# A fused decoder block on eight cores: ScalarE's evictions, sigmoids and norm roots change places at three points, and four sums move by one group

## The chip, the cores and the metric

The kernel runs on all 8 cores of one Trainium2 chip, one program on each, with no traffic between them. The metric is the device time of the slowest core, in microseconds (us). Each core has a matrix engine (TensorE, PE in the rows), a vector engine (VectorE, DVE), an activation engine (ScalarE, ACT), GpSimd (POOL, which here only starts weight loads), and SyncE (SP, which starts the loads and stores of the activations). Each engine works through its own instruction list in order and waits on semaphores for the others.

## What is computed

```python
def reference(x, c, ...):                       # D_MODEL 1024, D_FF 2816, float32
    mod = c @ w_ada + b_ada                     # six vectors: sh1, sc1, gt1, sh2, sc2, gt2
    h = rmsnorm(x, g_pre_mix) * (1.0 + sc1) + sh1
    u_pool, u_x, u_b, u_c, z_a, z_b = split(h @ w_in)
    pg = causal_multiscale_pool(u_pool)         # windows of 2, 4, 8 and 16 tokens
    y_a = einsum('bsgc,gcd->bsgd', pg, w_pool) * pool_scale
    y_b = (u_b * causal_dwconv(u_c * u_x, conv_w, conv_b)) @ w_bout
    merged = sigmoid(z_a) * y_a + sigmoid(z_b) * y_b
    x = x + gt1 * rmsnorm(merged @ w_o, g_post_mix)
    h = rmsnorm(x, g_pre_ffn) * (1.0 + sc2) + sh2
    gate, val = split(causal_dwconv(h @ w_up, ffn_conv_w, ffn_conv_b))
    x = x + gt2 * rmsnorm((gelu(gate) * val) @ w_down, g_post_ffn)
```

## The kernel before

Each core takes 2048 tokens in two groups (`g` = 0 and 1) of 1024, with 17 tokens of halo ahead of each. Channels lie on the partitions (8 chunks `c` of 128), tokens on the free axis. A group's 1041 columns are cut into three output tiles (`n` = 0, 1, 2) of 357 or 342 columns. A matmul group is 8 matmuls of 342 or 357 columns (22 in down), accumulated in one of the eight PSUM banks.

The order on each engine is written out by hand, one block of code for each, and the same on every core. Three mechanisms tie the engines together.

- Banks: TensorE's group number i takes bank i mod 8 (`take`), so it waits until what read group i-8 is done: ScalarE's sigmoid for the projection ZB, VectorE's product for the group `bo`, the norm root for a sum `ss`, and so on. An eviction or a sigmoid that is late stops TensorE eight groups later.
- Norms: squares are written into the buffer `aH` (or `aQ`), a matmul group against a matrix of ones (`ones(which, g, n)`) sums them over the channels, and ScalarE takes the root (`rs`: Ln, then Exp, which need another activation table than the sigmoid). VectorE multiplies (`prenorm_x`, L893) into three small buffers `aT`, and ScalarE scales and shifts six of the eight chunks (`prenorm_h`, L584). `which` is 1 for the norm ahead of the mixer, 2 after the mixer, 3 ahead of the FFN, 4 after it.
- Weights: GpSimd keeps a ring of 13 slots filled. A load waits for the last group that reads the slot's earlier weights.

Three places matter here.

**The affine step** (group 0 only). The first projection is computed on an unshifted `h`, since the modulation vectors `mod` come late. Once `ada(0)` to `ada(3)` are there, `aH` is written again with scale and shift (ScalarE L717 for chunks 0 to 4, VectorE L1071 for 5 to 7), VectorE masks the halo of tile 0 (L916), and only then may TensorE start the projection ZA. ScalarE evicts the pool projection (`u_evac`, L600) in the same stretch. VectorE forms the window sums (L932) and may begin those of chunk 6 only when ScalarE's last affine instruction is done.

**The third output tile** of the mixer, in both groups. TensorE runs, for n = 2: `bo` and ZB in turn for each chunk, with a sum behind `bo` 0 and another behind ZB 3; then `up(0, 0)`, then eight `wo` groups, with `ones(3, g, 1)` behind `wo` 3, then up groups, with `ones(2, g, 2)` and `ones(3, g, 2)` between them. ScalarE has for this tile two norm roots, the six instructions of `prenorm_h`, six sigmoids of ZB (L617), `o_evac` (L654), `squares2` (L660, of the mixer's output) and `square3` (L667, of the new x). VectorE has the products and merges (L969, L972), `postnorm2` (L980, L984), its own squares (L997, L1003) and `prenorm_x`.

**The entry of down** in group 0. TensorE computes eight down groups up to row block 17, then their rest, once the last product of the FFN is there (`GB`). Then comes `ones(1, 1, 0)`, the sum for the first tile of the next group. Its squares (`squares1`, L595) are taken by ScalarE from x of group 1, which SyncE begins to load (`stream`, L1228, into part of `aS`) only when `GB` is reached. `evac4` empties the down groups: ScalarE (L674) where c + n is even, VectorE (L1008) where it is odd. The second load of x waits for the last `prenorm_x` of the first tile.

## Time and profile before

| | |
|---|---|
| median of 3 runs | 1054.77 us (1054.73 to 1055.72) |
| the profiled execution | 1054.34 us |
| its span, first to last instruction, on core 2 (the slowest) | 1052.8 us |
| the spans of the eight cores | 1046.5 to 1052.8 us |
| TensorE matmuls busy | 977.9 us, 93% |
| VectorE, ScalarE busy | 672.6 us (64%), 527.8 us (50%) |

The profile is of core 2. Read first how much of the span TensorE works, then whom it waits for when it does not, then the instructions of the three engines around each of those waits. A time such as 276.48 is counted in us from the start of the span.

### The profile page before, as it was taken

How to read it: one execution, taken by the hardware profiler on the slowest of the kernel's cores; microseconds unless marked ns; L12 is line 12 of the kernel's file. 1: busy time of each engine (PE TensorE's matmuls, PEld its weight loads, DVE VectorE, ACT ScalarE, POOL GpSimd, SP SyncE). 2: the span in 40 equal slices, each digit the busy share in tenths (PEclk: the TensorE clock that was granted, in tenths of full speed). 3: DMA queues.
4: the chain of work that ended last, by engine and by line, in shares of the span. 5: the costliest groups of instructions: out<-in, count | busy, mean ns of one | idle time of the engine just before them, and what ended most of it. 6: DMA issues, size and time to landing. Idle time of an engine off the chain costs nothing.

```text
span 1052.8 us, 19579 instructions; the slowest of 8 cores (1046.5 to 1052.8 us)
## 1 busy us (share of the span) xinstructions
PE 977.9 (93%) x6912; PEld 647.3 (61%) x6912; DVE 672.6 (64%) x989; ACT 527.8 (50%) x972; POOL 89.7 (9%) x175
## 2 busy tenths in 40 slices
PE   2779999999899999997999999999989999999994
PEld 1456666666556666664666666666655666666662
DVE  4677354535645898994269885453664599899246
ACT  3444222235466887873455322223546688786131
POOL 3110211100100111001010010000010000000000
PEclk9799999999999999998999999999999999999997
DMA  9997599811671864425679929540166183331214
GB/s 219 171 173 129 84 170 159 130 21 21 102 119 19 142 97 75 68 43 118 134 141 221 229 34 165 89 82 1 22 110 111 30 131 63 56 56 30 42 32 129
DMA packets 29391, 104.44 MB, mean 99 GB/s; under 512 B 3312, under 2 KB 6512, under 8 KB 27760
## 3 DMA queue, kind: packets, MB, share of 16 engines
q0 software_dynamic: 24336, 86.06, 49.8%
q1 hardware_dynamic: 4960, 17.12, 5.9%
q8 instruction: 58, 0.95, 0.4%
q14 instruction: 37, 0.30, 0.1%
HBM read 176.57 MB, written 8.39 MB: 176 GB/s over the span
## 4 chain that ended last, share of the span: by engine, by line
PE 84%; DVE 5%; issue 4%; DMA 3%; ACT 3%; POOL 0%; DVEq 0%; ACTq 0%; SPq 0%; POOLq 0%
PE ps L347 71%; PE ps L415 12%; DMA ring<-w_ada 3%; DVE aG L932 2%; DVE aS L980 1%; DMA aS<-xT 1%; ACT aH L717 1%; PE ps L355 1%; ACT aH L595 1%; ACT aH L667 0%; ACT aH L584 0%; DVE aG L1164 0%; ACT L617 0%; DVE aS L1032 0%; ACT aG L600 0%
## 5 line engine op out<-in xcount | busy, mean ns | idle before, releaser
L347 PE MATMUL ps<-aH,ring 128*128 128x342 bf16 (+1 forms) x4416 | 662.2, 310 | 21.6 <-ACT aS L617 9.5
L347 PEld LDWEIGHTS ps<-aH,ring 128*128 128x128 bf16 x4416 | 428.3, 97 | 240.5 <-issue 24.1
L415 PE MATMUL ps<-aG,ring 128*128 128x342 bf16 (+1 forms) x1056 | 154.9, 308 | 0.0
L415 PEld LDWEIGHTS ps<-aG,ring 128*128 128x128 bf16 x1056 | 103.0, 98 | 50.6
L347 PE MATMUL ps<-aG,ring 128*128 128x342 bf16 x768 | 123.0, 314 | 0.0
L347 PEld LDWEIGHTS ps<-aG,ring 128*128 128x128 bf16 x768 | 76.0, 99 | 40.2
L629 ACT ACTIVATE aS<-ps 128x342 f32<-128x342 f32 x156 | 62.6, 452 | 30.8 <-PE ps L347 30.6
L932 DVE TENSOR_TENSOR aG<-aG 128x1040 f32<-128x1040 f32 (+3 forms) x40 | 49.5, 1238 | 16.9 <-ACT aG L600 10.0
L347 PE MATMUL ps<-aH,ones 128*128 128x342 bf16 (+1 forms) x144 | 28.6, 350 | 33.7 <-ACT aH L595 16.2
L1102 DVE TENSOR_TENSOR aS<-ps,aS 128x342 f32<-128x342 f32 (+1 forms) x48 | 24.7, 516 | 54.0 <-PE ps L347 53.9
L617 ACT ACTIVATE aS<-ps 128x342 f32<-128x342 f32 x48 | 21.2, 456 | 75.1 <-PE ps L347 75.1
L980 DVE TENSOR_TENSOR aS<-aS,aT 128x342 f32<-128x342 f32 (+1 forms) x96 | 48.2, 510 | 14.5 <-ACT aT L574 14.5
L629 ACT ACTIVATE aG<-ps 128x342 f32<-128x342 f32 x108 | 44.3, 453 | 26.3 <-PE ps L347 25.7
L1008 DVE COPY aS<-ps 128x342 f32<-128x342 f32 (+1 forms) x24 | 12.3, 513 | 65.6 <-PE ps L415 65.6
L984 DVE SCALAR_TENSOR_TENSOR aX<-aS,der,aX 128x342 f32<-128x342 f32 (+1 forms) x96 | 53.7, 570 | 0.0
L751 ACT ACTIVATE aS<-ps 128x342 f32<-128x342 f32 (+1 forms) x48 | 21.9, 456 | 62.8 <-PE ps L347 62.8
L969 DVE TENSOR_TENSOR aS<-ps,aS 128x342 f32<-128x342 f32 x48 | 24.7, 514 | 40.0 <-PE ps L347 33.4
L756 ACT ACTIVATE aS<-aS,prm_s 128x1026 f32<-128x1026 f32 x16 | 19.9, 1242 | 59.3 <-DVE aS L1102 59.3
L1207 POOL DMA_DIRECT2D ring<-w_up x44 | 23.2, 528 | 292.8 <-PE ps L347 286.9
L1032 DVE SCALAR_TENSOR_TENSOR aS<-aS,prm_s 128x1024 f32<-128x1024 f32 x36 | 44.6, 1281 | 2.2 <-ACT aS L643 2.2
L1207 POOL DMA_DIRECT2D ring<-w_in x48 | 25.7, 544 | 226.3 <-PE ps L347 116.4
L1036 DVE SCALAR_TENSOR_TENSOR aS<-aS,prm_s 128x1024 f32<-128x1024 f32 x36 | 44.6, 1280 | 0.0
(88 smaller groups left out, 904.0 us busy)
## 6 DMA issues: line engine op xcount, KB each, us to landing
ring<-w_in POOLq DMA_DIRECT2D x48, 512.0 KB, 21.3
ring<-w_up POOLq DMA_DIRECT2D x44, 512.0 KB, 7.6
ring<-w_ada POOLq DMA_DIRECT2D x24, 512.0 KB, 21.9
ring<-w_down POOLq DMA_DIRECT2D x32, 352.0 KB, 5.1
yT<-aX SPq DMA_DIRECT2D x3, 1368.0 KB, 16.7
ring<-w_bout POOLq DMA_DIRECT2D x8, 512.0 KB, 11.8
ring<-w_o POOLq DMA_DIRECT2D x8, 512.0 KB, 7.4
aX<-xT POOLq DMA_DIRECT2D x2, 1368.0 KB, 15.5
```

Of the source, the lines that this page charges most:

```text
L347: m = e.matmul(ps[:, 0:cols], l, r, start=i == 0, stop=i == len(pairs) - 1)
L415: m = e.matmul(ps[:, 0:wide(n, XO)], wd(g, c, f), gb(f, n), start=f == 0, stop=f == NFF - 1)
L629: e.activation(part(RR[s][v], n, XM), bank("up", g, f, v, n)[:, 0:wide(n, XM)], AF.Copy).then_inc(*RE.on("up", g, f, v, n))
L751: e.activation(part(UX[c % 2], n, XV), bank("ux", g, c, n)[:, 0:wide(n, XV)], AF.Copy).then_inc(*UXE.on("ux", g, c, n))
L932: e.tensor_tensor(dst[:, lo:NT], src[:, lo:NT], src[:, lo - sh:NT - sh], ALU.add).then_inc(*PL.on(g, c, st))
L969: e.tensor_tensor(TMPB[i % 2][:, 0:w], bank("bo", g, n, c)[:, 0:w], SIGB[i % 4][:, 0:w], ALU.mult).then_inc(*BM.on("bo", g, n, c))
L980: e.tensor_tensor(ov(c), ov(c), rst[:, 0:w], ALU.mult).then_inc(*ON.on(which, g, n, c))
L984: e.scalar_tensor_tensor(x, ov(c - 1), der(scol + c - 1), x, ALU.mult, ALU.add).then_inc(*XR.on(which, g, n, c - 1))
L1032: e.scalar_tensor_tensor(a[:, :], r[:, 1:1 + NO], prm(C_FW + 44 + ch), a[:, :], ALU.mult, ALU.add).then_inc(*A1.on(g, f, v, 1))
L1036: e.scalar_tensor_tensor(a[:, :], r[:, 0:NO], prm(C_FW + ch), a[:, :], ALU.mult, ALU.add).then_inc(*A1.on(g, f, v))
L1102: e.tensor_tensor(part(VV[s], n, XV), bank("uc", g, c, n)[:, 0:wide(n, XV)], part(UX[s], n, XV), ALU.mult).then_inc(*VE.on("uc", g, c, n))
L1207: e.dma_start(out=RING[s][:, 0:cols], in_=dr[wname][b]).then_inc(*WL[s].on(tag, by=16))
```

## The change

On TensorE, `ada(0)` to `ada(3)` move behind all of the projection's chunk 5, and four kinds of sums move: `ones(3, g, 1)` from behind `wo` 3 to behind `wo` 4, `ones(3, g, 2)` behind one more up group, and `ones(1, 1, 0)` behind `down(2, 2)` and `down(3, 0)`. On ScalarE:

- at the affine step the four (before: five) affine instructions of a tile stand ahead of the tile's two evictions, and the wait for the window sums 4 and 5 stands behind the first four; VectorE takes chunk 4;
- at the third tile the sigmoid of ZB 2 comes first, and the root `rs(2, g, 1)` goes behind `prenorm_h`; `squares2` are taken together from `wo` 4 on, and `square3` stand alone before;
- at the entry of down four evictions go ahead of the eight squares, and root and `prenorm_h` come behind one more eviction. VectorE moves its `prenorm_x` to match.

```diff
 # TensorE
-                        if c >= 4:
-                            ada(2 * c - 8)
-                            ada(2 * c - 7)
+                    for j in range(4):
+                        ada(j)
...
-                        if n == 2 and c == 3:
+                        if n == 2 and c == 4:
                             ones(3, g, 1)
...
                 up(g, 1, 1)
+                up(g, 2, 1)
                 ones(3, g, 2)
-                for f in range(2, FP):
+                for f in range(3, FP):
                     up(g, f, 1)
...
-                if g + 1 < NG:
-                    ones(1, g + 1, 0)
                 down(g, 2, 2)
                 for c in range(3, NCH - TAILC):
                     for n in range(NTILE):
                         down(g, c, n)
+                        if g + 1 < NG and (c, n) == (3, 0):
+                            ones(1, g + 1, 0)
 # ScalarE
-                    e.wait_ge(*PGR.at(g, 4))
-                    e.wait_ge(*PGR.at(g, 5))
                     e.wait_ge(*DERS.at(0))
                     for n in range(NTILE):
+                        e.wait_ge(*FULL.at("p", g, NCH - 1, n))
+                        for c in range(4):
+                            a = e.activation(hv(c, n, 0), xrs(n, c), AF.Identity, bias=mod(c), scale=der(c))
+                        a.then_inc(*HA.on(1, g, n))
+                        if n == 0:
+                            e.wait_ge(*PGR.at(g, 4))
+                            e.wait_ge(*PGR.at(g, 5))
                         u_evac(g, 6, n)
                         u_evac(g, 7, n)
-                        for c in range(5):
-                            a = e.activation(hv(c, n, 0), xrs(n, c), AF.Identity, bias=mod(c), scale=der(c))
-                        a.then_inc(*HA.on(1, g, n))
...
                 for n in range(NTILE):
+                    if n >= 1:
+                        sig_b(g, n, 2)
+                    if n == 1:
+                        rs(2, g, 0, RSB[0])
                     if n == 2:
                         rs(3, g, 0, RSA[0])
-                    if n >= 1:
-                        if n == 1:
-                            sig_b(g, n, 2)
-                        rs(2, g, n - 1, RSB[(n - 1) % 2])
-                    if n == 2:
                         prenorm_h(2, g, 0, 16, 24)
-                    for c in range(3 if n == 1 else 2, NCH):
+                        rs(2, g, 1, RSB[1])
+                    for c in range(3 if n >= 1 else 2, NCH):
                         sig_b(g, n, c)
...
-                        if c >= 1:
+                        if n < 2 and c >= 1:
                             squares2(g, n, c - 1)
...
+                        if n == 2 and c >= 4:
+                            squares2(g, n, 2 * c - 8)
+                            squares2(g, n, 2 * c - 7)
...
-                if more:
-                    squares1(g + 1, 0)
                 for c in range(NCH - TAILC):
                     for n in range(NTILE):
                         evac4(g, c, n)
-                        if more and (c, n) == (2, 1):
+                        if more and (c, n) == (2, 0):
+                            squares1(g + 1, 0)
+                        if more and (c, n) == (3, 0):
                             rs(1, g + 1, 0, RSA[0])
                             prenorm_h(1, g + 1, 0, 0, 0)
 # VectorE
-                        for c in range(5, NCH):
+                        for c in range(4, NCH):
                             m = e.tensor_scalar(hv(c, n, 0), xrs(n, c), der(c), mod(c), ALU.mult, ALU.add)
...
-                        if more and (c, n) == (2, 1):
+                        if more and (c, n) == (3, 0):
                             for k in range(NCH):
                                 prenorm_x(1, g + 1, 0, k, RSA[0], 0, 0)
```

ScalarE at the affine step of group 0, before (`aG<-ps` is an eviction of the pool projection, `aH<-aS,mod,der` the affine instruction, L608 the sigmoid of ZA):

```order
22 L600 ACTIVATE aG<-ps 128x357 x2
23 L717 ACTIVATE aH<-aS,mod,der 128x357 x5
24 L600 ACTIVATE aG<-ps 128x342 x2
25 L717 ACTIVATE aH<-aS,mod,der 128x342 x5
26 L600 ACTIVATE aG<-ps 128x342 x2
27 L717 ACTIVATE aH<-aS,mod,der 128x342 x5
28 L608 ACTIVATE aS<-ps 128x342 x24
```

And ScalarE at the same place after the change:

```order
22 L714 ACTIVATE aH<-aS,mod,der 128x357 x4
23 L600 ACTIVATE aG<-ps 128x357 x2
24 L714 ACTIVATE aH<-aS,mod,der 128x342 x4
25 L600 ACTIVATE aG<-ps 128x342 x2
26 L714 ACTIVATE aH<-aS,mod,der 128x342 x4
27 L600 ACTIVATE aG<-ps 128x342 x2
28 L608 ACTIVATE aS<-ps 128x342 x24
```

The affine instructions of each tile have gone ahead of its evictions, and there are four of them.

ScalarE at the third output tile of group 0 (group 1 alike), from the roots to the first `wo` evictions, before (L571 and L574 are the two halves of a root, L584 `prenorm_h`, L617 the sigmoid, L629 the eviction of an up group, L654 `o_evac`, L667 `square3`, L660 `squares2`):

```order
90 L571 ACTIVATE aT<-ps,epsb 128x342
91 L574 ACTIVATE aT<-aT 128x342
92 L571 ACTIVATE aT<-ps,epsb 128x342
93 L574 ACTIVATE aT<-aT 128x342
94 L584 ACTIVATE aH<-aT,mod,der 128x342 x6
95 L617 ACTIVATE aS<-ps 128x342 x6
96 L629 ACTIVATE aG<-ps 128x342 x2
97 L654 ACTIVATE aS<-ps 128x342
98 L667 ACTIVATE aH<-aX 128x342 x2
99 L654 ACTIVATE aS<-ps 128x342
100 L660 ACTIVATE aH<-aS 128x342
101 L667 ACTIVATE aH<-aX 128x342 x2
```

And there after the change:

```order
90 L617 ACTIVATE aS<-ps 128x342
91 L571 ACTIVATE aT<-ps,epsb 128x342
92 L574 ACTIVATE aT<-aT 128x342
93 L584 ACTIVATE aH<-aT,mod,der 128x342 x6
94 L571 ACTIVATE aT<-ps,epsb 128x342
95 L574 ACTIVATE aT<-aT 128x342
96 L617 ACTIVATE aS<-ps 128x342 x5
97 L629 ACTIVATE aG<-ps 128x342 x2
98 L654 ACTIVATE aS<-ps 128x342
99 L667 ACTIVATE aH<-aX 128x342 x2
100 L654 ACTIVATE aS<-ps 128x342
101 L667 ACTIVATE aH<-aX 128x342 x2
```

One sigmoid of six is now first, one root of two is behind the six affine instructions, and no `squares2` stands between the first `square3`.

ScalarE at the entry of down in group 0, before (L595 are the squares of the next group's x, L674 the down evictions):

```order
204 L595 ACTIVATE aH<-aS 128x357 x8
205 L674 ACTIVATE aS<-ps 128x340
206 L674 ACTIVATE aS<-ps 128x342 x2
207 L674 ACTIVATE aS<-ps 128x340
208 L571 ACTIVATE aT<-ps,epsb 128x357
209 L574 ACTIVATE aT<-aT 128x357
210 L584 ACTIVATE aH<-aT,mod,der 128x357 x6
```

And there after the change:

```order
204 L674 ACTIVATE aS<-ps 128x340
205 L674 ACTIVATE aS<-ps 128x342 x2
206 L674 ACTIVATE aS<-ps 128x340
207 L595 ACTIVATE aH<-aS 128x357 x8
208 L674 ACTIVATE aS<-ps 128x342
209 L571 ACTIVATE aT<-ps,epsb 128x357
210 L574 ACTIVATE aT<-aT 128x357
```

Four evictions have gone ahead of the squares, and a fifth stands between the squares and the root.

## Rows read from the trace of the kernel before

**Rows 1.** The page: busy us, share of the span and instructions of each engine.
```profile
PE 977.9 (93%) x6912; PEld 647.3 (61%) x6912; DVE 672.6 (64%) x989; ACT 527.8 (50%) x972; POOL 89.7 (9%) x175
```

**Rows 2.** TensorE's waits: engine, line, waited for: us in total, times, longest.
```profile
PE ps L347 <- ACT aS L617: 9.5, 2, 4.8
PE ps L347 <- ACT aH L667: 7.2, 4, 2.3
```

**Rows 3.** Timeline, TensorE, affine step: start us, us, what, count [idle before <-releaser].
```profile
74.88 8.84 PE L347 MATMUL ps<-aH,ring 128*128 128x342 bf16 x48 [4.53 <-DVE aH L916]
...
88.42 4.82 PE L347 MATMUL ps<-aH,ring 128*128 128x342 bf16 x32 [0.64 <-DVE aG L960]
...
97.97 2.20 PE L347 MATMUL ps<-aH,ring 128*128 128x342 bf16 x14 [0.66 <-DVE aG L960]
```

**Rows 4.** Timeline, ScalarE, affine step, the third tile's five affine instructions.
```profile
77.94 2.93 ACT L717 ACTIVATE aH<-aS,mod,der 128x342 bf16<-128x342 f32 x5
```

**Rows 5.** Timeline, VectorE, affine step: affine, mask, window sums of chunk 6.
```profile
69.90 1.21 DVE L1071 TENSOR_SCALAR aH<-aS,der,mod 128x357 bf16<-128x357 f32 x3
74.06 0.30 DVE L916 TENSOR_TENSOR aH<-aH,tab_s 128x136 bf16<-128x136 bf16 x1 [2.94 <-ACT aH L717]
...
81.04 5.26 DVE L932 TENSOR_TENSOR aG<-aG 128x1040 f32<-128x1040 f32 x4 [4.47 <-ACT aH L717]
```

**Rows 6.** Timeline, TensorE, third output tile of group 0.
```profile
276.48 2.44 PE L347 MATMUL ps<-aH,ring 128*128 128x342 bf16 x8 [4.76 <-ACT aS L617]
...
295.64 1.33 PE L347 MATMUL ps<-aH,ones 128*128 128x342 bf16 x8 [2.29 <-ACT aH L667]
296.81 6.48 PE L347 MATMUL ps<-aG,ring 128*128 128x342 bf16 x32
...
322.04 1.32 PE L347 MATMUL ps<-aH,ones 128*128 128x342 bf16 x8 [1.29 <-ACT aH L667]
```

**Rows 7.** Timeline, ScalarE, third output tile of group 0.
```profile
268.33 0.55 ACT L571 ACTIVATE aT<-ps,epsb 128x342 f32<-128x342 f32 x1 [1.08 <-PE ps L347]
...
269.36 1.78 ACT L584 ACTIVATE aH<-aT,mod,der 128x342 bf16<-128x342 f32 x3
272.77 1.80 ACT L584 ACTIVATE aH<-aT,mod,der 128x342 bf16<-128x342 f32 x3 [1.62 <-DVE aT L893]
274.59 1.28 ACT L617 ACT_TABLE_LOAD   x1
275.88 1.15 ACT L617 ACTIVATE aS<-ps 128x342 f32<-128x342 f32 x3
```

**Rows 8.** Timeline, VectorE, there: `prenorm_x` begins; last merge; last square of tile 1.
```profile
267.42 1.40 DVE L893 TENSOR_TENSOR aT<-aX,aT 128x342 f32<-128x342 f32 x3 [3.76 <-ACT aT L574]
...
287.10 0.52 DVE L972 TENSOR_TENSOR aG<-aS,aG 128x342 bf16<-128x342 f32 x1
...
292.76 0.52 DVE L1003 TENSOR_TENSOR aH<-aX 128x342 bf16<-128x342 f32 x1
```

**Rows 9.** Windows: stretch, us, busy of the engines, TensorE's granted clock, DMA share, GB/s.
```profile
75.00:77.00 2.00, 2.00 (x8) 1.05 (x7) 1.57 (x5) 2.00 (x5) 0.00 (x0) 0.50 1.04 178
330.00:400.00 70.00, 70.00 (x510) 46.89 (x508) 58.47 (x52) 56.97 (x94) 7.38 (x14) 1.00 0.65 104
```

**Rows 10.** Timeline, TensorE, down of group 0: the sums of tiles 0 and 1.
```profile
491.33 2.54 PE L347 MATMUL ps<-aH,ones 128*128 128x357 bf16 x8 [5.88 <-ACT aS L674]
...
520.48 1.32 PE L347 MATMUL ps<-aH,ones 128*128 128x342 bf16 x8 [0.65 <-ACT aH L595]
```

**Rows 11.** Timeline, ScalarE, down of group 0: the first tile's squares.
```profile
487.62 3.23 ACT L595 ACTIVATE aH<-aS 128x357 bf16<-128x357 f32 x8 [10.84 <-DMA aS<-xT]
```

**Rows 12.** Tile aS on SyncE's queue, the second and third loads of x: start and landing.
```profile
L1228 SPq DMA_DIRECT2D aS<-xT x1: 328/328/328, 501.0 to 501.0; - x1
DMA to landing us min/median/max: 12.9/12.9/12.9
...
DMA to landing us min/median/max: 7.1/7.1/7.1
```

## Prediction, made before the changed kernel was timed

> **What bounds the kernel now.** I read four views. The page first: TensorE's matmuls are busy for 93% of the span [rows 1], so the other engines matter only where TensorE waits for them. Then TensorE's waits. The two largest lines that the change touches, ScalarE's sigmoid L617 with 9.5 us and the squares L667 with 7.2 us [rows 2], occur two and four times: the same places in both groups. Then the timelines around each place, in the kernel's order. Last the windows, for the clock: in the long up stretch the granted clock is 1.00 (2.4 GHz), behind a long pause 0.50 (1.2 GHz) [rows 9].
>
> That second level has a price. The 32 matmuls behind the pause of 2.29 us take 6.48 us [rows 6], where 32 alike take 4.82 behind a pause of 0.64 [rows 3]: 1.6 us lost. The 48 behind the pause of 4.53 take 8.84 us [rows 3] instead of 7.1 (48 x 0.145, and the tail): again about 1.6. Behind the pauses of 0.64 [rows 3] and 1.29 us [rows 6] nothing is lost; the 8 matmuls there take the usual 1.32. So I count 1.6 us more for each pause of 2.3 us or longer, and none for 1.3 or shorter. A group of 8 costs 1.165 us (4.82 less the last matmul's tail of 0.16, by four), one of 22 costs 3.2.
>
> **The affine step, once.** TensorE resumes at 74.88, 0.8 us behind the start of VectorE's mask at 74.06, which waited 2.94 us for ScalarE's five affine instructions [rows 3, 5]. Those now start while VectorE still forms the window sums of chunk 5, so ScalarE's four are long done. The mask then follows VectorE's own four: three take 1.21 us from 69.90 [rows 5], four 1.6, so it starts at 71.6 and TensorE at 72.4: 2.5 us gained. The pause stays over 3 us, since the projection also ends earlier (a short bank wait goes with the four `ada` moved), so its slow restart stays. Behind it TensorE waits twice for VectorE's products, 0.64 and 0.66 us [rows 3]. VectorE's chain to them starts at 81.04, released by ScalarE's last affine instruction [rows 5]. An affine instruction costs 0.59 us (2.93 for five [rows 4]). ScalarE now waits for VectorE until 70.0, then does two evictions (0.8), four affine, two evictions, four affine and the last two evictions: 70.0 + 3 x 0.8 + 8 x 0.59 = about 77, 4 us earlier. That is more than the 2.5 of TensorE, so both short waits go. Sum 2.5 + 0.6 + 0.7 = **3.8 us**. Moving chunk 4 costs VectorE three instructions of 0.4 us in time in which it was idle (2.94 and 4.47 us [rows 5]). Bounds: 2.5 (both short waits stay) and 4.4 (no slow restart).
>
> **The third output tile, in each group.** Before, TensorE waits 4.76 us at 276.48 [rows 6]: the bank of ZB 5 is free only after the sigmoid of ZB 2, the first at 275.88, behind two roots, six `prenorm_h` and a table load [rows 7]. That sigmoid now runs ahead of all these, and ZB 5 finds its bank free. TensorE goes on at 271.6 (276.48 - 4.76, less the 0.15 by which a group's modelled end overlaps the next), does three groups until 275.05, and then needs the sigmoid of ZB 3. When does that come? The first product of VectorE is at 267.42 [rows 8], and `prenorm_h` can follow 0.6 later at 268.0 instead of 269.36, as the second root is out of the way. The second triple began 3.4 us behind the first [rows 7], since VectorE feeds it; that stays: 271.4 to 273.2. Then root (268.33 to 269.36, so 1.0), table load 1.28, sigmoid 0.46 [rows 7], 0.15 to TensorE: 276.2. A new wait of 1.2 us, short enough for the full clock. Gain 4.76 - 1.2 + 1.6 = 5.2.
>
> Next is the start of `wo`, which needs the last merge. It ended without a wait before; VectorE now merges each chunk in about 1.9 us with its share of `postnorm2`, from 276.2 on, and ends the last at 283.35, where TensorE arrives at 283.2: minus 0.2. Next `ones(3, g, 1)`. It waited 2.29 us for ScalarE's last `square3` [rows 6]. VectorE's last square began 5.7 us behind its last merge (287.10 to 292.76 [rows 8]), so now at 288.5, done by 289.0; ScalarE, rid of the `squares2` between, is done at 289.1; TensorE, with one `wo` group more, arrives at 289.3. The 2.29 and their slow restart go: 3.9. At `ones(3, g, 2)` the wait of 1.29 [rows 6] was for a square behind the eviction of the up group just ahead; an up group between covers it with 2.3 us. Cover of the later steps: `prenorm_h(2, g, 2)` has two up groups less before it is needed, and I find it done 0.6 us ahead. Sum 5.2 - 0.2 + 3.9 + 1.3 = **10.2 us**, twice: 20.4. Bounds for each: 7.4 (the new wait passes 2 us and restarts slowly) and 11.4 (no new wait).
>
> At this place a rule of the skill speaks against the sum. In the rows the table load begins 0.02 us behind the last `prenorm_h` (272.77 + 1.80 = 274.57, then 274.59) and the sigmoid 1.29 us behind that [rows 7]. The Trainium skill ("ScalarE: Activation LUTs", What ACT_TABLE_LOAD costs) adds a drain of about 1.38 us to every switch of table; by that, as an estimate, the sigmoid of ZB 3 would come at 277.6 and TensorE's new wait would be 2.6 us. The row shows no such time, and I go by the row.
>
> **The entry of down, once.** `ones(1, 1, 0)` waits 5.88 us, starts at 491.33 and restarts slowly [rows 10]: its squares begin at 487.62, when the load of x lands [rows 11], and end at 490.85. Now TensorE goes on at 485.45 with `down(2, 2)`, whose bank ScalarE empties ahead of the squares, and `down(3, 0)`: 6.4 us, to 491.85. The squares are then ready: 5.88 + 1.5 gone. But the root behind the sum moves only by 0.7 us, and with it the second load of x. It was started at 501.0 and took 12.9 us to land, the third one 7.1 [rows 12]; beside the second weight loads were under way, and there will be as many, some of them earlier. Started at 500.2, in 12 us, it lands at 512.2; eight squares 3.1, so `ones(1, 1, 1)` can start at 515.5. TensorE arrives at 520.48 - 0.65 - 7.4 = 512.4. A new wait of 3.1 us takes the place of the 0.65, with a slow restart. Gain 520.48 - 515.5 - 1.6 = **3.4 us**. Bounds: 8.0 (landing in 8 us, no wait) and 0 (landing in 15). I take 12 because it is nearest to the row of the same load.
>
> **Sum.** 3.8 + 20.4 + 3.4 = 27.6 us off the span of 1052.8: 1025.2. The execution took 1.5 us more than its span, and the median lies 0.4 above that execution: **1027.2 us**, 2.6% less.
>
> **The rivals.**
> - Down gives all: the second load lands in about 8 us, as the third did, and nothing waits. 4.6 us more, 1022.6. For it: some weight loads are done earlier. Against: the row of this load says 12.9. Chance 0.13.
> - Down gives nothing: weight loads of `w_in`, started earlier because down runs earlier, delay the load to 15 us, and the pause only changes its place. 1030.6. Chance 0.13.
> - The mixer gives half: the wait of 1.2 us for ZB 3 is really over 2, by a drain such as the page states or a late VectorE, and restarts slowly. 2.8 us less for each group: 1032.8. Chance 0.11.
> - Slower than before: with the pauses gone the chip grants dense matmuls less clock. A stretch at 1.2 GHz loses half of its length, so it decides from 55 us of such stretches on, where the 27.6 us are lost; with 80 us, 40 are lost, and the time is 1067. Against: in 70 dense us, with eight cores at work, the clock is 1.00 [rows 9]. The Trainium skill ("TensorE: Matmul & The Clock Gate", Seeing it yourself) says that three or more cores of a die with dense matmuls are held at 13/16 of the clock; by that, as an estimate, some 120 us of matmuls would eat the gain. This trace doesn't show that level. Chance 0.05, of which 0.02 near the point at which it decides.
> - The moves don't take effect as described: the sigmoid of ZB 2 needs an extra table load, or a bank lies otherwise than counted, so each mixer tile gains nothing: 1047.6. Chance 0.02.
>
> **How the numbers follow.** The forecast has 0.56. The range from 1022.3 to 1033.0 holds it and the three near rivals, and leaves out the last two and the tails. What a measurement of this kernel can tell from no change is about 0.2%, 2 us. Faster by more: 0.95. Within: 0.02, the clock near its deciding point. Slower: 0.03, the clock beyond it.
>
> **What would show it.** Right: TensorE's wait for the mask at about 72.4; no wait of 4.76 for L617 but one of about 1.2, in each group; no wait for L667; near 485 (all of it some 14 us earlier) none, and one of about 3 us for the squares L595 of the second tile, released by a load of x. Wrong: a wait for L617 over 2 us with clock 0.50 behind it, a wait between the early down groups and their rest, a granted clock under 1.00 in the up stretch, or new waits for `ring` loads.

## The result, and the profile after

| | median us | lowest to highest |
|---|---|---|
| kernel before | 1054.78 | 1054.73 to 1055.72 |
| changed kernel | 1030.78 | 1030.34 to 1031.40 |

The ratio is 0.9771, with a 95% interval from 0.9754 to 0.9788: 24.0 us, 2.3% less. The forecast was 1027.2 us with a range from 1022.3 to 1033.0. The sign came out and most of the size; 3.6 us of the gain did not. Some executions of either kernel take longer, with the cores of one or both dies at a lower mean granted clock (down to 0.81, with 1224 us, in one execution of `only_affine`), and all times, ratios and traces here are of executions without that.

The profiled execution took 1031.40 us, 1.5 us more than the span of its slowest core, as before. That core is now another one:

```profile
core 2: 1026.8 us, clock 0.981
...
core 7: 1029.9 us, clock 0.979
```

Core 2, on whose trace the prediction was worked out, went from 1052.8 to 1026.8: 26.0 us. Core 7 went from 1049.0 to 1029.9: 19.1 us. The mean over all eight cores is 23.2 us.

The changed kernel, core 7: first, from the page, the engines' busy time (against [rows 1]), then TensorE's waits at the places of the change (against [rows 2], which are of core 2).

```profile
PE 972.8 (94%) x6912; PEld 645.9 (63%) x6912; DVE 673.1 (65%) x992; ACT 527.5 (51%) x969; POOL 89.7 (9%) x175
...
PE ps L347 <- ACT aH L595: 19.2, 2, 14.8
...
PE ps L347 <- DVE aH L921: 3.4, 1, 3.4
PE ps L347 <- ACT aS L617: 2.3, 2, 1.3
```

ScalarE has three instructions less and VectorE three more (chunk 4 of the affine step). The wait for the sigmoids L617 fell from 9.5 to 2.3 us, and the squares of `postnorm2` (L667, 7.2 us) are gone from the list. The squares L595 now stand there twice. The wait of 14.8 is the one at the start of the kernel; the other, 4.4 us, is new and lies in down.

Core 2, the timeline of TensorE in the affine step (columns as in [rows 3]):

```profile
72.81 8.74 PE L347 MATMUL ps<-aH,ring 128*128 128x342 bf16 x48 [3.45 <-DVE aH L921]
...
83.13 7.15 PE L347 MATMUL ps<-aH,ring 128*128 128x342 bf16 x48
```

The resumption came at 72.8 (forecast 72.4, before 74.88), and neither of the two short waits of [rows 3] is left. VectorE and ScalarE there, against [rows 4] and [rows 5]:

```profile
72.15 0.30 DVE L921 TENSOR_TENSOR aH<-aH,tab_s 128x136 bf16<-128x136 bf16 x1
...
77.14 3.93 DVE L937 TENSOR_TENSOR aG<-aG 128x1040 f32<-128x1040 f32 x3 [1.74 <-ACT aG L600]
```
```profile
74.33 2.37 ACT L714 ACTIVATE aH<-aS,mod,der 128x342 bf16<-128x342 f32 x4
76.58 0.79 ACT L600 ACTIVATE aG<-ps 128x342 f32<-128x342 f32 x2
```

The mask no longer waits for ScalarE (2.94 us before). ScalarE's last four affine instructions end at 76.7 and its last two evictions, which VectorE needs, at 77.4, and the window sums of chunk 6 begin at 77.14, where the forecast had "about 77" and [rows 5] had 81.04.

Core 2, TensorE, third output tile of group 0 (against [rows 6]):

```profile
272.75 1.32 PE L347 MATMUL ps<-aG,ring 128*128 128x342 bf16 x8 [1.33 <-ACT aS L617]
...
280.16 5.97 PE L347 MATMUL ps<-aG,ring 128*128 128x342 bf16 x40 [0.27 <-DVE aG L977]
286.26 1.32 PE L347 MATMUL ps<-aH,ones 128*128 128x342 bf16 x8
287.42 3.65 PE L347 MATMUL ps<-aG,ring 128*128 128x342 bf16 x24
...
310.70 1.32 PE L347 MATMUL ps<-aH,ones 128*128 128x342 bf16 x8
```

Of waits of 4.76, 2.29 and 1.29 us there remain one of 1.33 and one of 0.27. The clock stays up as well: the 24 matmuls behind `ones(3, 0, 1)` take 3.65 us, the full speed. ScalarE there (against [rows 7]):

```profile
259.94 0.46 ACT L617 ACTIVATE aS<-ps 128x342 f32<-128x342 f32 x1 [1.17 <-PE ps L347]
...
268.02 1.80 ACT L584 ACTIVATE aH<-aT,mod,der 128x342 bf16<-128x342 f32 x3 [1.62 <-DVE aT L898]
269.73 0.53 ACT L571 ACTIVATE aT<-ps,epsb 128x342 f32<-128x342 f32 x1
...
270.86 1.28 ACT L617 ACT_TABLE_LOAD   x1
272.15 1.50 ACT L617 ACTIVATE aS<-ps 128x342 f32<-128x342 f32 x4
```

The sigmoid of ZB 2 is the first row, ahead of everything. The second root stands behind `prenorm_h`, and the table load begins 0.02 us behind it (270.35 + 0.49 = 270.84), the sigmoid 1.29 us behind the load's start. So the drain of about 1.38 us that the Trainium skill ("ScalarE: Activation LUTs", What ACT_TABLE_LOAD costs) adds to a switch doesn't show here either. With it the wait would have been, as an estimate from that figure, 2.7 us, and it is 1.33.

Core 2, TensorE in down of group 0 (against [rows 10]), with the squares and the load of x (against [rows 11] and [rows 12]):

```profile
477.98 1.38 PE L347 MATMUL ps<-aH,ones 128*128 128x357 bf16 x8
479.20 19.23 PE L415 MATMUL ps<-aG,ring 128*128 128x342 bf16 x132
501.87 1.61 PE L347 MATMUL ps<-aH,ones 128*128 128x342 bf16 x8 [3.44 <-ACT aH L595]
503.27 4.79 PE L415 MATMUL ps<-aG,ring 128*128 128x342 bf16 x22
```
```profile
498.48 3.14 ACT L595 ACTIVATE aH<-aS 128x342 bf16<-128x342 f32 x8 [2.67 <-PE ps L415]
```
```profile
L1233 SPq DMA_DIRECT2D aS<-xT x1: 328/328/328, 486.4 to 486.4; - x1
DMA to landing us min/median/max: 11.9/11.9/11.9
```

The wait of 5.88 us for tile 0 is gone. One of 3.44 us for tile 1 is there in its place (forecast 3.1), with 4.79 us for 22 matmuls behind it that otherwise take 3.35. The load of x was started at 486.4 and landed 11.9 us later, at 498.3, and the squares began 0.2 us behind that: the releaser named in the row, TensorE, had long been done. On core 7 the same row names the load itself:

```profile
499.93 3.14 ACT L595 ACTIVATE aH<-aS 128x342 bf16<-128x342 f32 x8 [3.59 <-DMA aS<-xT]
...
503.32 2.44 PE L347 MATMUL ps<-aH,ones 128*128 128x342 bf16 x8 [4.36 <-ACT aH L595]
```

Where the time went, from the start of the same matmuls on each core in both traces, beginning with the first matmul of the projection (us gained):

| stage | forecast | core 2 | mean of 8 cores | the cores' range |
|---|---|---|---|---|
| affine step | 3.8 | 3.8 | 3.8 | 2.5 to 4.7 |
| third tile, group 0 | 10.2 | 9.9 | 9.0 | 8.3 to 9.9 |
| down of group 0, up to group 1 | 3.4 | 3.3 | 2.5 | 0.4 to 3.9 |
| third tile, group 1 | 10.2 | 10.0 | 8.8 | 8.6 to 8.7 on seven, 10.0 on core 2 |
| last matmul to the end of the span | 0 | -1.0 | -1.0 | -2.2 to 0.5 |
| sum | 27.6 | 26.0 | 23.2 | |

On core 2 every step is within 0.3 us of the forecast, but for the end. The other cores gained less at the third tile, though the same waits went on all of them.

### The profile page after: what moved, and what is told of

Its sections match the earlier page's. It is cut to its first block, busy times and chain, and to the rows that moved or that the text cites. A ratio compares the mean times of both kernels' runs of the same rounds, so it can differ in the third digit from the quotient of the medians.

```text
span 1029.9 us, 19582 instructions; the slowest of 8 cores (1021.1 to 1029.9 us)
## 1 busy us (share of the span) xinstructions
PE 972.8 (94%) x6912; PEld 645.9 (63%) x6912; DVE 673.1 (65%) x992; ACT 527.5 (51%) x969; POOL 89.7 (9%) x175
## 4 chain that ended last, share of the span: by engine, by line
PE 88%; DMA 4%; DVE 3%; issue 2%; ACT 1%; POOL 0%; DVEq 0%; ACTq 0%; SPq 0%; POOLq 0%
PE ps L347 75%; PE ps L415 13%; DMA ring<-w_ada 3%; DMA aS<-xT 1%; DVE aG L937 1%; DVE aT L898 1%; PE ps L355 1%; DVE aS L985 1%; ACT aH L595 0%; ACT L571 0%; DVE aS L974 0%; POOL aX L1216 0%; ACT aH L698 0%; ACT L617 0%; DVE aH L1076 0%
## 5 line engine op out<-in xcount | busy, mean ns | idle before, releaser
L347 PE MATMUL ps<-aG,ring 128*128 128x342 bf16 x768 | 119.0, 307 | 2.8 <-ACT aS L617 2.3
L629 ACT ACTIVATE aS<-ps 128x342 f32<-128x342 f32 x156 | 62.4, 454 | 29.3 <-PE ps L347 29.1
L937 DVE TENSOR_TENSOR aG<-aG 128x1040 f32<-128x1040 f32 (+3 forms) x40 | 49.5, 1237 | 14.1 <-ACT aG L600 11.6
L617 ACT ACTIVATE aS<-ps 128x342 f32<-128x342 f32 x48 | 21.1, 458 | 68.5 <-PE ps L347 65.0
L629 ACT ACTIVATE aG<-ps 128x342 f32<-128x342 f32 x108 | 44.2, 455 | 22.5 <-PE ps L347 22.0
L1212 POOL DMA_DIRECT2D ring<-w_up x44 | 23.2, 528 | 274.4 <-PE ps L347 268.5
## 6 DMA issues: line engine op xcount, KB each, us to landing
ring<-w_bout POOLq DMA_DIRECT2D x8, 512.0 KB, 10.8
```

The lines of the kernel that those rows point to most:

```text
L347: m = e.matmul(ps[:, 0:cols], l, r, start=i == 0, stop=i == len(pairs) - 1)
L629: e.activation(part(RR[s][v], n, XM), bank("up", g, f, v, n)[:, 0:wide(n, XM)], AF.Copy).then_inc(*RE.on("up", g, f, v, n))
L937: e.tensor_tensor(dst[:, lo:NT], src[:, lo:NT], src[:, lo - sh:NT - sh], ALU.add).then_inc(*PL.on(g, c, st))
L1212: e.dma_start(out=RING[s][:, 0:cols], in_=dr[wname][b]).then_inc(*WL[s].on(tag, by=16))
```

## The experiments

All ratios are to the kernel before, from runs on the same chip as the experiment. The runs of parts 1 and 2, of 3 and 4, and of 5 and 6 were made on three chips, on which the kernel before took 1056.5, 1057.1 and 1055.7 us; so ratios are compared, and times only within one of these. The gains by stage are taken against the trace of the kernel before on the first chip.

**1. Each part alone.** Theory 1 is the sum of the prediction. The rival is that the parts lean on each other, so that each alone gives less or more than in the whole. `only_affine`:

```diff
-                        if c >= 4:
-                            ada(2 * c - 8)
-                            ada(2 * c - 7)
+                    for j in range(4):
+                        ada(j)
...
                     for n in range(NTILE):
+                        e.wait_ge(*FULL.at("p", g, NCH - 1, n))
+                        for c in range(4):
+                            a = e.activation(hv(c, n, 0), xrs(n, c), AF.Identity, bias=mod(c), scale=der(c))
+                        a.then_inc(*HA.on(1, g, n))
...
                         u_evac(g, 6, n)
                         u_evac(g, 7, n)
-                        for c in range(5):
-                            a = e.activation(hv(c, n, 0), xrs(n, c), AF.Identity, bias=mod(c), scale=der(c))
-                        a.then_inc(*HA.on(1, g, n))
...
-                        for c in range(5, NCH):
+                        for c in range(4, NCH):
```

> The kernel before with the affine step's edits alone (the four ada behind chunk 5, four affine instructions ahead of the evictions, chunk 4 on VectorE). Theory 1, the three places add up: TensorE's wait for the mask falls from 4.5 to 3.4 us and starts 2.4 us earlier, the waits of 0.64 and 0.66 go, and the 3.8 us (mean over the cores of the full change at this place) stay to the end: 1054.8 - 3.8 = 1051.0. Theory 2, the stretch behind it is paced by something that doesn't move (the weight loads, VectorE): under 1.5 us is left at the start of the FFN, 1053.5 or more.

Ratio 0.9967 [0.9955, 0.9978], 3.5 us less. TensorE's wait for the mask on core 2:

```profile
72.41 9.97 PE L347 MATMUL ps<-aH,ring 128*128 128x342 bf16 x48 [3.43 <-DVE aH L917]
```

The cores' mean gain at this stage is 3.6 us; the forecast for it was 3.8. On this core the 48 matmuls behind the pause took 9.97 us, not 8.7: the price of one and the same pause differs, and the next section comes back to it.

`only_tile3` has the changes between `sig_b`, the roots, `squares2`, `square3` and the two sums, and nothing else:

```diff
-                        if n == 2 and c == 3:
+                        if n == 2 and c == 4:
                             ones(3, g, 1)
...
                 up(g, 1, 1)
+                up(g, 2, 1)
                 ones(3, g, 2)
...
+                    if n >= 1:
+                        sig_b(g, n, 2)
+                    if n == 1:
+                        rs(2, g, 0, RSB[0])
                     if n == 2:
                         rs(3, g, 0, RSA[0])
-                    if n >= 1:
-                        if n == 1:
-                            sig_b(g, n, 2)
-                        rs(2, g, n - 1, RSB[(n - 1) % 2])
-                    if n == 2:
                         prenorm_h(2, g, 0, 16, 24)
+                        rs(2, g, 1, RSB[1])
...
-                        if c >= 1:
+                        if n < 2 and c >= 1:
                             squares2(g, n, c - 1)
...
+                        if n == 2 and c >= 4:
+                            squares2(g, n, 2 * c - 8)
+                            squares2(g, n, 2 * c - 7)
```

> The kernel before with the edits of the third output tile alone, in both groups. Theory 1: waits of 1.3 and 0.3 us take the place of 4.76, 2.29 and 1.29 in each group, 6.7 us each, and on top of it a slow restart of 1.6 us for each of two pauses only on the cores on which the clock really fell there; the mean over the cores is 8.9 for a group, so 1054.8 - 17.8 = 1037.0. Theory 2 (the prediction's): the slow restart is lost by each pause on each core, 10.2 for a group, 1034.4.

Ratio 0.9819 [0.9806, 0.9832], 19.1 us less: halfway between the two theories (17.8 and 20.4). By stage the cores' means are 9.35 and 8.83 us, 18.2 for the two groups, nearer to the first.

`only_down`:

```diff
-                if g + 1 < NG:
-                    ones(1, g + 1, 0)
                 down(g, 2, 2)
...
                         down(g, c, n)
+                        if g + 1 < NG and (c, n) == (3, 0):
+                            ones(1, g + 1, 0)
...
-                if more:
-                    squares1(g + 1, 0)
...
-                        if more and (c, n) == (2, 1):
+                        if more and (c, n) == (2, 0):
+                            squares1(g + 1, 0)
+                        if more and (c, n) == (3, 0):
                             rs(1, g + 1, 0, RSA[0])
...
-                        if more and (c, n) == (2, 1):
+                        if more and (c, n) == (3, 0):
                             for k in range(NCH):
                                 prenorm_x(1, g + 1, 0, k, RSA[0], 0, 0)
```

> The kernel before with the edits at the entry of down alone. Theory 1: the wait of 3.6 to 6.6 us ahead of the first tile's sum goes, and a wait of 2.3 to 5 us for the second tile's squares comes, since the second load of x lands 11 to 13 us behind its start; the mean over the cores is 2.5, so 1052.3. Theory 2: without the other two parts the load finds the queues otherwise and nothing waits; 8 us, 1046.8.

Ratio 0.9987 [0.9978, 0.9996], 1.4 us less. Core 2, the timeline of TensorE, and the load of x that released it:

```profile
518.42 2.44 PE L347 MATMUL ps<-aH,ones 128*128 128x342 bf16 x8 [5.49 <-ACT aH L595]
```
```profile
L1228 SPq DMA_DIRECT2D aS<-xT x1: 328/328/328, 500.9 to 500.9; - x1
DMA to landing us min/median/max: 14.0/14.0/14.0
```

The new wait is 3.3 to 5.6 us on the eight cores, and the load takes 11.7 to 14.1. Both are longer than expected (2.3 to 5 and 11 to 13 us), and the gain is smaller (1.4 us, not 2.5). The three parts together give 3.5 + 19.1 + 1.4 = 24.0 us, the whole change 24.2 (0.9771 of 1056). Each of these figures is known to about 1 to 2 us. Within that they add up, and no part of the missing time is seen to lie in how they combine.

**2. What holds the second load of x.** Theory: weight loads that are under way beside it. Rival: the load takes 12 us for a reason of its own, and holding weights back changes nothing. `hold_weights` is the changed kernel with one wait in GpSimd's queue of weight loads: the first loads for group 1 are started only when the second load of x has landed.

```diff
                     e.wait_ge(*FULL.at(*final_group(plan[i - NSLOT][0])))
+                if tag == ("P", 1, 0):
+                    e.wait_ge(*XSL.at(1))
                 e.dma_start(out=RING[s][:, 0:cols], in_=dr[wname][b]).then_inc(*WL[s].on(tag, by=16))
```

> The changed kernel, with GpSimd's first weight load for the mixer of group 1 (and by the ring's order all behind it) held until the second load of x has landed. Theory 1, the weight loads are what makes that load slow: it lands in 6 to 8 us instead of 11 to 13, TensorE's wait for the second tile's squares falls from 2.3 to 5 us to 0.5 or less, its slow restart goes: 4.7 us less than the changed kernel, 1026.1; the weights come in time, no new wait for the ring. Theory 2, the load is slow for another reason (its start on SyncE, the other cores): it still takes over 10 us, and the time stays 1030.8. Theory 3: the held weights come late and TensorE waits for the ring at the mixer of group 1.

Ratio 0.9723 [0.9710, 0.9736], 29 us less than before. Core 2:

```profile
499.21 1.32 PE L347 MATMUL ps<-aH,ones 128*128 128x342 bf16 x8 [0.65 <-DVE aS L1013]
```
```profile
L1235 SPq DMA_DIRECT2D aS<-xT x1: 328/328/328, 486.6 to 486.6; - x1
DMA to landing us min/median/max: 7.0/7.0/7.0
```

Started 0.2 us later than in the changed kernel, the load lands 4.9 us earlier. The wait for L595 is gone, what is left is 0.65 us as in [rows 10] (for an eviction by VectorE now), TensorE waits for no weights of group 1 on any core, and the stage gains 7.4 us (mean of the cores) instead of 2.5. The rival is out. This version beats the changed kernel by some 5 us (0.9723 against 0.9771).

**3. The changed kernel again**, as a base for the undoing of single steps on the same chip.

> The changed kernel once more, as the yardstick of the three beside it. Both theories: 2.3% under the kernel before, TensorE's waits as in its first profile (1.3 and 1.0 us for the sigmoids, 2.3 to 5 us for the second tile's squares).

Ratio 0.9775 [0.9761, 0.9789], 1033.2 us.

**4. Single steps of the third tile undone.** `sig_back` puts the sigmoid of ZB 2 behind the roots and `prenorm_h` again:

```diff
                 for n in range(NTILE):
-                    if n >= 1:
-                        sig_b(g, n, 2)
                     if n == 1:
+                        sig_b(g, n, 2)
                         rs(2, g, 0, RSB[0])
...
-                    for c in range(3 if n >= 1 else 2, NCH):
+                    for c in range(3 if n == 1 else 2, NCH):
```

> The changed kernel with the sigmoid of ZB 2 behind prenorm_h and the root again, all else as changed. Theory 1, this one instruction's place carries the first stall: TensorE waits 4.9 us for it instead of 1.3 for the next one, 3.6 us more in each group, and the slow restart of 1.3 to 2.8 us comes back: 10 to 12 us slower than the changed kernel. Theory 2, the sigmoid alone is worth little, since the next bank would be late just as well: under 4 us.

Ratio 0.9872 [0.9858, 0.9886]: 1043.4 us, 10.2 more than the changed kernel.

```profile
274.31 2.44 PE L347 MATMUL ps<-aH,ring 128*128 128x342 bf16 x8 [4.83 <-ACT aS L617]
276.55 2.48 PE L347 MATMUL ps<-aG,ring 128*128 128x342 bf16 x8
```

The old wait is back, and the sixteen matmuls behind it take twice their time. Per group 3.9 us of gain are left of 8.9: this one sigmoid carries 5.0 us of each group (the prediction had 5.2).

`sum_back` puts `ones(3, g, 1)` back by one group of `wo`:

```diff
-                        if n == 2 and c == 4:
+                        if n == 2 and c == 3:
                             ones(3, g, 1)
```

> The changed kernel with the sum ones(3, g, 1) behind wo 3 again. Theory 1: ScalarE's and VectorE's last squares of tile 1 are done 5.6 us behind the start of wo, four wo groups take 4.65, so TensorE waits 0.9 us there in each group, without a slow restart: 1.8 us slower. Theory 2: with the squares of the output out of ScalarE's way the sum was ready anyway, and nothing changes.

Ratio 0.9794 [0.9780, 0.9808], 2.5 us more than the changed kernel.

```profile
286.71 1.33 PE L347 MATMUL ps<-aH,ones 128*128 128x342 bf16 x8 [1.29 <-ACT aH L667]
```

The wait is back with 1.29 us and no slow matmuls behind it: 1.2 us a group.

`root_back` has the second root ahead of `prenorm_h`, as before the change:

```diff
                         rs(3, g, 0, RSA[0])
-                        prenorm_h(2, g, 0, 16, 24)
                         rs(2, g, 1, RSB[1])
+                        prenorm_h(2, g, 0, 16, 24)
```

> The changed kernel with one edit of the third tile undone: the root rs(2, g, 1) ahead of prenorm_h again, the sigmoid of ZB 2 still first. Theory 1, the move of the root is worth next to nothing: its 1.0 us is paid ahead of prenorm_h or behind it, in both cases ahead of the table load and the sigmoid of ZB 3; the wait of 1.3 us stays between 1.3 and 1.7 us and the time within 1 us of the changed kernel. Theory 2, VectorE's feeding of prenorm_h overlaps with the root only where the root is behind: the sigmoid comes 1 us later, the pause passes 2 us and restarts slowly on some cores: 3 to 5 us slower than the changed kernel.

Ratio 0.9771 [0.9757, 0.9785], no different. ScalarE and, below, TensorE on core 2:

```profile
265.52 1.79 ACT L584 ACTIVATE aH<-aT,mod,der 128x342 bf16<-128x342 f32 x3
268.93 1.81 ACT L584 ACTIVATE aH<-aT,mod,der 128x342 bf16<-128x342 f32 x3 [1.62 <-DVE aT L898]
270.76 1.28 ACT L617 ACT_TABLE_LOAD   x1
```
```profile
272.65 1.32 PE L347 MATMUL ps<-aG,ring 128*128 128x342 bf16 x8 [1.29 <-ACT aS L617]
```

`prenorm_h` begins 0.92 us later (265.52 against 264.60), but no root stands behind it, and the table load comes at the same time. This step of the change is worth nothing.

**5. Can the wait in down be moved away?** `sum_later` puts `ones(1, 1, 1)` behind more groups of down, and its squares behind those of tile 0's last norm.

```diff
-                        if n == 0 and c == 7 and g + 1 < NG:
-                            ones(1, g + 1, 1)
                         if n >= 1 and c == 3 + n:
                             ones(4, g, n - 1)
+                        if n == 1 and c == 5 and g + 1 < NG:
+                            ones(1, g + 1, 1)
...
                     squares4(g, n)
                     if more and n == 0:
+                        squares1(g + 1, 1)
                         rs(1, g + 1, 1, RSA[1])
```

> The changed kernel with the second tile's sum ones(1, 1, 1) two down groups later (behind down(5, 1)) and its squares behind squares4 on ScalarE; the weight loads are not held. Theory 1, the pause there is only the load's lateness of 2.3 to 5 us, and 5.2 us of down groups more cover it: 4 to 5 us less than the changed kernel, about 0.9730 of the kernel before, the same as held weights give. Theory 2, what hangs behind the sum (root, prenorm, the third load of x, the projection of group 1) has no room for 5 us: the wait appears again at the third tile's sum or ahead of the projection, and little is gained.

Ratio 0.9762 [0.9744, 0.9779], which overlaps that of the changed kernel. The wait for L595 is gone, and another has come 20 us later, core 2:

```profile
523.42 2.44 PE L347 MATMUL ps<-aQ,ones 128*128 128x342 bf16 x8 [3.40 <-DVE aQ L1019]
```

The stage gains 3.1 us instead of 2.5. The pause has only changed its place. The traces show how. VectorE, core 2, `sum_later` and below it the changed kernel:

```profile
508.65 1.90 DVE L897 TENSOR_TENSOR aT<-aS,aT 128x342 f32<-128x342 f32 x4 [8.64 <-ACT aT L574]
```
```profile
505.05 1.91 DVE L898 TENSOR_TENSOR aT<-aS,aT 128x342 f32<-128x342 f32 x4 [5.16 <-ACT aT L574]
```

With the sum, the root behind it is later, so VectorE's `prenorm_x` for the second tile begins 3.6 us later. All that stands behind it on VectorE moves along: the eviction and the squares which the later sum needs begin at 521.8, before at 518.2. This order of TensorE's groups does not make up for a late load.

**6. The wait for the mask.** `mask_first` is `hold_weights` with VectorE's affine step and mask of tile 0 ahead of the window sums of chunk 5, and all of ScalarE's affine instructions ahead of its evictions:

```diff
-                        if n == 0:
-                            e.wait_ge(*PGR.at(g, 4))
-                            e.wait_ge(*PGR.at(g, 5))
+                    e.wait_ge(*PGR.at(g, 4))
+                    e.wait_ge(*PGR.at(g, 5))
+                    for n in range(NTILE):
                         u_evac(g, 6, n)
                         u_evac(g, 7, n)
...
-                    window_sums(g, 5)
                     for n in range(NTILE):
+                        if n == 1:
+                            window_sums(g, 5)
                         e.wait_ge(*FULL.at("p", g, NCH - 1, n))
                         for c in range(4, NCH):
```

> The changed kernel with held weights, and at the affine step VectorE's part of tile 0 and the mask ahead of the window sums of chunk 5, ScalarE's affine instructions all ahead of the evictions. Theory 1, the pause only changes its place: TensorE goes on into ZA of tile 0 at once (no wait of 3.4 us for the mask), but tile 1 then waits about 3 us for VectorE's affine part or the evictions, both behind the window sums that end at 73; between 0 and 2 us less than held weights alone. Theory 2, the mask was what counted: 4 us less.

Ratio 0.9722 [0.9707, 0.9737], the same as `hold_weights`.

```profile
73.80 6.23 PE L347 MATMUL ps<-aH,ring 128*128 128x342 bf16 x32 [3.56 <-ACT aG L600]
```

The mask is not waited for any more, but the evictions of the projection L600 hold TensorE for 3.56 us at the same place: they wait for the window sums of chunk 5, which are now later. So the 3.4 us that the changed kernel has left there are not won by this exchange: both orders give the same end.

## Why the prediction was right, and where 3.6 us were lost

**Affine step: right.** Forecast 3.8, the cores' mean 3.8; alone 3.5 (whole kernel). Resumption at 72.8 instead of 72.4, both short waits gone, the slow restart kept: 48 matmuls in 8.74 us. The upper bound stated for this step, 4.4 us with no slow restart, is too low by the prediction's own terms: 3.8 + 1.6 is 5.4.

**Third tile, the waits: right.** ZB 5 without a wait, ZB 3 with 1.33 (forecast 1.2), `wo` with 0.27 (0.2), both sums of `postnorm2` with none. `sig_back` shows that the first large term belongs to the step it was put to (5.0 us, counted 5.2). Of the second, counted 3.9 for `ones(3, g, 1)`, `sum_back` shows 1.2 us to belong to the moved sum; the rest was put to the `squares2` that left and to the slow restart, and neither those nor the 1.3 us of `ones(3, g, 2)` were undone by themselves. One argument fell: that moving the second root brings the sigmoid forward. It was counted as 1.36 us for `prenorm_h` and 1.0 us back for the root behind it, 0.4 us for the move; `root_back` shows the two to cancel.

**Third tile, the price of a restart: mis-sized.** This is the step that missed: "So I count 1.6 us more for each pause of 2.3 us or longer". It was read from one core, core 2. The pause of 2.29 us before `ones(3, g, 1)` is the same on all cores, but what follows it is not. Kernel before, timeline and windows (columns as in [rows 9]) of core 0:

```profile
296.56 1.32 PE L347 MATMUL ps<-aH,ones 128*128 128x342 bf16 x8 [2.29 <-ACT aH L667]
297.72 2.48 PE L347 MATMUL ps<-aG,ring 128*128 128x342 bf16 x16
```
```profile
296.00:298.00 2.00, 1.44 (x10) 1.00 (x11) 0.06 (x1) 0.20 (x1) 0.00 (x0) 1.00 1.05 158
```

and the window of core 2 at the same time:

```profile
296.00:298.00 2.00, 2.00 (x12) 1.17 (x11) 0.00 (x0) 0.00 (x0) 0.00 (x0) 0.71 0.99 150
```

Sixteen matmuls behind the same pause take 2.48 us on core 0, at the full clock; on core 2, 32 took 6.48 [rows 6]. From `ones(3, g, 1)` to `ones(2, g, 2)` a core takes either 10.47 or 12.14 us. Of 48 such stretches (before, `only_affine`, `only_down`; eight cores, two groups) 16 are the long kind: 1.67 us in a third of the cases. In the kernel before they were core 2 in both groups and cores 3 and 7 in group 0, so core 2 had more to win than any other. That is the pattern of the gains: in group 0, 8.3 us on cores 0, 1, 4 and 6, which had no slow restart to remove there, and 9.6 to 9.9 on cores 2, 3 and 7, which had one. Core 5, with 9.5, had a longer slow stretch behind the wait of 4.76 us instead (18.2 us where most cores took 17.0). In the mean it makes 9.0 + 8.8 = 17.8 us out of 20.4: 2.6 of what is missing.

Behind longer pauses the price differs as well. TensorE, core 7 of the changed kernel, behind the mask, where core 2 took 8.74 us:

```profile
72.01 10.07 PE L347 MATMUL ps<-aH,ring 128*128 128x342 bf16 x48 [3.43 <-DVE aH L921]
```

Eight of the runs have this pause of 3.4 us, 64 cases with eight cores each. Against 7.0 us at full speed, the 48 matmuls lost 1.3 to 1.7 us in 37 cases, 2.6 to 2.9 us in 26, and nothing in one. Core 7, the slowest of the profiled execution, is one of the 26.

**Down: right in kind, 0.9 us too high in the mean.** The rows showed the wait that would come (3.1 forecast, 3.44 on core 2, 4.36 on core 7) and what it waits for. The load landed in 10.8 to 13.4 us on the eight cores; in the kernel before it took from 9.1 to 13.0, and core 2 stood near the upper end with 12.9. What a core gains is the old pause less the new one, each with the slow matmuls behind it. Core 2 had an old pause of 5.88 us to win, but cores 1, 3, 4 and 7 only 3.6 to 3.8. On cores 3, 4 and 7 the new pause is 3.6 to 4.4 us, and they gained 0.4 to 1.5. On core 1 the load landed quickest, in 10.8 us, the new pause is 2.29 with no slow matmuls behind it, and the core gained 3.9, the most of all. In `after_again`, on another chip, the mean of this stage was 1.8 us. The rival "down gives nothing" named this mechanism, weight loads beside the load of x; `hold_weights` shows it to be real: the load lands in 7.0 to 8.9 us, and the stage gives 7.4 of the 8.0 us that the rival "down gives all" promised.

**The end: counted at nothing, took 1.0 us.** From the last matmul to the end of the span the cores need 1.0 us more than before. On core 7 it is the last stores of y. Before, and after:

```profile
L1255 SPq DMA_DIRECT2D yT<-aX x8: 332/333/977, 1038.7 to 1044.6; - x8
DMA to landing us min/median/max: 3.4/3.8/4.4
```
```profile
L1260 SPq DMA_DIRECT2D yT<-aX x8: 332/333/982, 1017.8 to 1023.8; - x8
DMA to landing us min/median/max: 5.2/5.8/5.9
```

The same eight stores take 2 us longer. In `only_down` and `hold_weights`, where the eight cores' last matmuls lie within 3 us (each counted from its core's own start), this end is 15 to 17 us long; in `only_affine`, where they are spread over 7 us, 12.6 to 13.5. Over all twelve traces the mean end is 13.2 to 14.5 us where this spread is 5.6 us or more, and 15.2 to 16.2 where it is 4.8 or less. It looks as if the cores' last stores hinder one another when they come together. But the kernels before and after have the same spread, 5.6 and 5.8 us, and the mean end is 13.6 us in one and 14.5 in the other. No run was made for that, so the cause stays open.

**Which core sets the time: not considered.** 27.6 less 2.6, 0.9 and 1.0 is 23.1, the cores' mean of 23.2. The span of the slowest core fell by 22.9, from 1052.8 (core 2) to 1029.9 (core 7): core 2 gained 26.0, and the time is set now by a core that gained less. The medians differ by 24.0, since the profiled execution lay 0.4 us below the median before and 0.6 above it after; that 1.1 us of the agreement is chance.

**Rivals.** The clock did not fall: in 70 dense us it is full on all eight cores. Core 2:

```profile
330.00:400.00 70.00, 70.00 (x523) 47.04 (x522) 64.61 (x57) 58.78 (x94) 6.88 (x13) 1.00 0.65 105
```

So the hold at 13/16 of the clock for three or more busy cores of a die, in the Trainium skill ("TensorE: Matmul & The Clock Gate", Seeing it yourself), doesn't show in the traced executions, with eight cores at work. The mixer's new wait stayed at 1.33 us, with full speed behind it. The moves took effect.

## What to carry to other kernels

Before a stall is priced from the slowest core, look at the same place on all cores: the wait is usually the same, but what the clock does behind it and how long a load takes are not, and here the mean over the cores (23.2 us) was nearer to the kernel's gain (24.0) than the slowest core's 26.0. When a wait goes, follow the next load that the freed engine will need: here one wait added to the queue of weight loads, so that the load of x goes alone, was worth more (5 us) than the whole reordering of that stage (1.4 us alone, 2.5 in the whole change). Undo single steps of a change that helps: one sigmoid moved ahead of a chain of norm work carried 10 of the 24 us, one moved root carried nothing.

## What the runs showed of the hardware

- Behind a pause of 2.29 us TensorE's matmuls ran at the granted clock of 0.50 for a while in 16 of 48 cases and at 1.00 in the others, with the same instructions around them. From 70 to 1000 us of the twelve traces, the matmuls behind pauses of 2.7 us and more were slow in all but 4 of 239 cases, and behind some 500 pauses of 0.25 to 1.4 us in none. No pause between 1.4 and 2.2 us occurs there.
- A short pause can cost the clock as well. It did so once on each of two cores of `only_tile3`, ahead of the affine step, where TensorE had just run `ada` groups with matmuls of one column. On the other six cores the same pause was followed by the same 40 matmuls in 6.0 us. Core 2:

```profile
64.04 7.65 PE L347 MATMUL ps<-aH,ring 128*128 128x357 bf16 x40 [1.37 <-DVE mod L924]
```

- A load of 1.4 MB on SyncE's queue lands in 7.0 to 8.9 us when the weight loads of the next group are held back, and in 10.8 to 13.4 us (9.1 to 13.0 in the kernel before, 11.7 to 14.1 in `only_down`) when they are not.
- The last eight stores of core 7 took 5.8 us (median) to land in the changed kernel and 3.8 before, for a cause that is not shown.
